# Routing of a top-2-of-8 expert layer: router products, transposes of h and x, two-part lists of rows

**Trace summary.** The page is one execution under the profiler, slowest core; times in us unless marked ns, Lnnn a source line. Parts: engine busy times, 40 slices in busy tenths (PEclk is TensorE's granted clock), DMA queues, the critical chain, the costliest instruction groups (busy, mean ns, idle before and its releaser), DMA issues.

```text
span 1642.2 us, 22971 instructions
## 1 busy us (share of the span) xinstructions
PE 1585.5 (97%) x7667; PEld 1324.2 (81%) x7668; DVE 1016.3 (62%) x1671; ACT 853.3 (52%) x1315; POOL 245.1 (15%) x296
## 2 busy tenths in 40 slices
PE   9999999999999999999999999999999999999990
PEld 6788888788888888888888887878788888888880
DVE  6656766654444433356567656746668889876665
ACT  5446664442323233234366643555557887865653
POOL 2004662000000000010046630000101110010102
PEclk9999999999999999999999999999999999999995
DMA  7432122323332333353321225166768999987774
GB/s 208 120 107 65 55 65 77 103 90 102 91 103 90 103 93 93 96 139 108 109 65 56 65 78 191 53 218 224 214 223 296 379 360 362 372 276 231 217 237 171
DMA packets 78968, 258.97 MB, mean 158 GB/s; under 512 B 12368, under 2 KB 12368, under 8 KB 78368
## 3 DMA queue, kind: packets, MB, share of 16 engines
q1 hardware_dynamic: 71488, 240.73, 44.6%
q0 software_dynamic: 7392, 17.12, 3.7%
HBM read 244.17 MB, written 9.47 MB: 154 GB/s over the span
## 4 chain that ended last, share of the span: by engine, by line
PE 87%; DVE 6%; issue 2%; DMA 2%; ACT 2%; ACTq 0%; SPq 0%; POOLq 0%; DVEq 0%; POOL 0%; PEldq 0%
PE ps L1395 17%; PE ps L1396 17%; PE ps L1397 17%; PE ps L1737 6%; PE ps L1739 6%; PE ps L1738 6%; PE ps L1735 4%; PE ps L1736 4%; PE ps L1577 2%; PE ps L1610 1%; DVE m_lo L982 1%; PE ps L1590 1%; PE ps L1609 1%; PE ps L1589 1%; PE ps L1717 1%
## 5 line engine op out<-in xcount | busy, mean ns | idle before, releaser
L982 DVE TENSOR_TENSOR m_lo<-m_raw,m_hi 128x1024 fp32r<-128x1024 f32 (+1 forms) x285 | 324.5, 1161 | 111.6 <-ACT m_hi L712 106.4
L712 ACT ACTIVATE m_hi<-m_raw 128x1024 fp32r<-128x1024 f32 (+1 forms) x285 | 284.5, 1010 | 167.0 <-PE ps L1736 131.1
L1395 PE MATMUL ps<-h_hi,w_hi 128*128 128x512 f32 x888 | 354.0, 399 | 1.6 <-DVE w_lo L977 1.6
L672 ACT ACTIVATE w_hi<-raw 128x1024 fp32r<-128x1024 f32 (+1 forms) x169 | 177.1, 1048 | 328.4 <-PE ps L1397 325.2
L1396 PE MATMUL ps<-h_lo,w_hi 128*128 128x512 f32 x888 | 346.8, 391 | 0.0
L1397 PE MATMUL ps<-h_hi,w_lo 128*128 128x512 f32 x888 | 346.6, 390 | 0.0
L977 DVE TENSOR_TENSOR w_lo<-raw,w_hi 128x1024 fp32r<-128x1024 f32 x137 | 165.6, 1209 | 135.4 <-ACT w_hi L672 134.7
L1397 PEld LDWEIGHTS ps<-h_hi,w_lo 128*128 128x128 f32 x888 | 166.7, 188 | 36.0
L1395 PEld LDWEIGHTS ps<-h_hi,w_hi 128*128 128x128 f32 x888 | 167.1, 188 | 28.0 <-issue 2.7
L1396 PEld LDWEIGHTS ps<-h_lo,w_hi 128*128 128x128 f32 x888 | 167.4, 189 | 25.9 <-issue 0.7
L1737 PE MATMUL ps<-m_hi,xt_hi 128*128 128x512 f32 (+1 forms) x384 | 145.2, 378 | 6.0 <-DVE m_lo L982 4.0
(11 more groups left out here) (254 smaller groups left out, 2895.0 us busy)
## 6 DMA issues: line engine op xcount, KB each, us to landing
m_raw<-moe_g SPq DMA_DIRECT2D x135, 512.0 KB, 5.5
m_raw<-moe_down SPq DMA_DIRECT2D x88, 512.0 KB, 4.7
raw<-w_in SPq DMA_DIRECT2D x68, 512.0 KB, 3.5
m_raw<-moe_g SPq DMA_DIRECT2D x64, 384.0 KB, 4.5
raw<-w_gu SPq DMA_DIRECT2D x44, 512.0 KB, 3.5
raw<-w_out SPq DMA_DIRECT2D x16, 512.0 KB, 3.6
raw<-w_down SPq DMA_DIRECT2D x16, 512.0 KB, 3.5
raw<-w_a SPq DMA_DIRECT2D x8, 512.0 KB, 3.5
```

Source lines behind the costliest of these rows:

```text
L672: A.activation(split_of(n, 0, cols)[0], raw[:, n % RAW, 0:cols], ACT.Copy).then_inc(hi_ready, 1)
L712: A.activation(m_hi[:, u % M_SPL, 0:cols], m_raw[:, u % M_RAW, 0:cols], ACT.Copy).then_inc(m_hi_ready, 1)
L982: V.tensor_tensor(m_lo[:, u % M_SPL, 0:cols], m_raw[:, u % M_RAW, 0:cols], m_hi[:, u % M_SPL, 0:cols].bitcast(F32), ALU.subtract).then_inc ...
L1395: E.matmul(ps[:, bank, :], wh, hi, start=first, stop=False)
```

**Old kernel.**

| | us |
|---|---|
| median of 3 runs | 1641.47 |
| lowest and highest | 1640.99 and 1643.70 |
| the profiled execution | 1643.94 |
| its span, first to last instruction | 1642.2 |
| PE busy, share of the span | 1585.5 (97%) |
| DVE busy | 1016.3 (62%) |
| ACT busy | 853.3 (52%) |
| mean granted TensorE clock | 0.986 |

**Computes.**

```python
def moe_swiglu(h, w_router, w_gate, w_up, w_down):
    logits = (h @ w_router).astype(jnp.float32)
    top_v, top_i = lax.top_k(logits, TOP_K)
    top_w = jax.nn.softmax(top_v, axis=-1)
    combine = jnp.sum(jax.nn.one_hot(top_i, N_EXPERTS, dtype=jnp.float32)
                      * top_w[..., None], axis=-2).astype(h.dtype)
    out = jnp.zeros_like(h)
    for e in range(N_EXPERTS):
        out = out + combine[..., e:e + 1] * swiglu(h, w_gate[e], w_up[e], w_down[e])
    return out
```

**Patch.**

- **Router.** The `hi` and `lo` parts of the router's 8 columns now stand side by side in one 16-column tile, and each block is two products: both parts times `h_hi`, both parts times `h_lo`. The result has 16 rows; DVE adds the halves with one more reduce. Only 8 of 128 columns of each block are split, so ACT and DVE handle 64 numbers a partition for this unit, not 1024. PE turns 16 rows of logits, not 128.
- **Rows.** ACT writes h in full precision (`h32`), one copy of 128x512 for each of the 8 blocks during the out projection (`H32_AT`): into the place of `gf_row` and into raw buffers that have become free. `turn_h` is 8 transposes of `h32` a tile, not 16 products. The first half of tile 0 is turned ahead of the logits. `ident_r` and its copy at the start are gone.
- **Lists.** The 16 columns of the first round are compared, summed and written first, and `lists_ready` counts them alone. The other 32 follow, and POOL waits for them behind the second expert's gather. `turn_x(0)` and `turn_x(1)` now stand ahead of the sum of the lists, `turn_x(2)` and `turn_x(3)` behind it. DVE waits for the last `turn_h` before it writes `row_hit`.
- **Banks.** The rows of slot 1 go to PSUM banks 4 and 5. The waits of `turn_rows` for the split of slot 0 are gone; in the loop the second turn waits for `at_lo_ready`. Six `keep_warm` products stand between the two turns ahead of the loop. A pass now starts when slot 0 is split and waits for slot 1 at its first product of slot 1.

The core of the diff:

```diff
-        ident_r = sb("ident_r", [P, P], F32R)
-        logits_T = y_stage[:, 0, 0:T]
+        logits_T = y_stage[0:2 * EXPERTS, 0, 0:T]
+        SOON = SLOTS * EXPERTS
+        H32_AT = ((0,), (1,), (), (), (2,), (3,), (4, 5, 6), (7,))
+        TURN_BANKS = (0, 4)
...
 ACT, out projection
+                    if layer == DEPTH - 1 and n + 2 == last:
...
+                        A.activation(router_parts()[0], router_raw, ACT.Copy).then_inc(hi_ready, 1)
...
+                        for k in H32_AT[u]:
...
+                            A.activation(h32(k), xs[:, k, :], ACT.Copy, scale=gains[:, gain_of(norm_i + 1), k:k + 1]).then_inc(h32_ready, 1)
...
 PE, transposes of h
-                for k in range(KD):
-                    out = ps[:, x_bank(t) + k // 4, (k % 4) * P:(k % 4 + 1) * P]
-                    E.matmul(out, h_hi[:, k, t * P:(t + 1) * P], ident_r[:], start=True, stop=False)
-                    mm = E.matmul(out, h_lo[:, k, t * P:(t + 1) * P], ident_r[:], start=False, stop=True)
+                for k in range(k0, k1):
+                    if t == 0:
+                        E.wait_ge(h32_ready, k + 1)
+                    tr = E.transpose(ps[:, x_bank(t) + k // 4, (k % 4) * P:(k % 4 + 1) * P], h32(k)[:, t * P:(t + 1) * P], ident[:])
...
 PE, router
-                mm = h_part(U_ROUTER, LOGIT_BANK, k, 3)
+                both = w_hi[:, U_ROUTER % SPL, k * P:k * P + 2 * EXPERTS]
+                E.wait_ge(h_lo_ready, 3 * KD + k + 1)
+                E.matmul(ps[0:2 * EXPERTS, LOGIT_BANK, :], both, h_hi[:, k, :], start=k == 0, stop=False)
+                mm = E.matmul(ps[0:2 * EXPERTS, LOGIT_BANK, :], both, h_lo[:, k, :], start=False, stop=k == KD - 1)
             mm.then_inc(unit_done, 1)
             mean_square(3)
-            E.wait_ge(ident_ready, 1)
+            turn_h(0, 0, 4)
...
 POOL
             gather(1)
+            pool.wait_ge(lists_ready, 2)
...
 PE, in the pass
-                        E.wait_ge(xt_lo_ready, i * 4 + (4 * first + 4))
+                        E.wait_ge(xt_lo_ready, i * 4 + (4 * first + 2))
...
+                            if u == 1:
+                                E.wait_ge(xt_lo_ready, i * 4 + (4 * first + 4))
...
+                                    if u == 0 and sl:
+                                        E.wait_ge(xt_lo_ready, i * 4 + (4 * first + 4))
...
+                                    else:
+                                        E.wait_ge(at_lo_ready, i * 6 + (6 * first + SLOTS + 2 * len(CHUNKS)))
```

More of the change, by code:

```diff
@@ L1187, in _ @@
                     n = n0 + U_OUT + u
-                    if layer == 0 or n + 2 <= last:
+                    if layer == DEPTH - 1 and n + 2 == last:
+                        V.wait_ge(hi_ready, last + 1)
+                        V.tensor_tensor(router_parts()[1], router_raw, router_parts()[0].bitcast(F32), ALU.subtract).then_inc(lo_ready, 1)
+                    elif layer == 0 or n + 2 < last:
                         split_lo(n + 2)
@@ L1247, in _ @@
             V.wait_ge(rinv_ready, 4)
-            link(V.tensor_tensor(lg, ps[:, 2, :].rearrange("p (t c) -> p t c", c=P)[:, :, 0:EXPERTS], each(rinv[:, 3, :]), ALU.mult))
+            halves_of = ps[:, 2, :].rearrange("p (t c) -> p t c", c=P)[:, :, 0:2 * EXPERTS].rearrange("p t (i e) -> p t e i", e=EXPERTS)
+            link(V.tensor_reduce(key, halves_of, AX.X, ALU.add))
+            link(V.tensor_tensor(lg, key, each(rinv[:, 3, :]), ALU.mult))
             def largest(values, chosen, top):
@@ L1292, in _ @@
             V.wait_ge(lists_summed, 1)
-            sums = ps[:, 2, 0:2 * LISTS].rearrange("p (c i) -> p c i", i=2)
-            V.tensor_scalar(lists[:, :, 0], sums[:, :, 0], float(PAD_H), None, ALU.add)
-            link(V.tensor_scalar(lists[:, :, 1], sums[:, :, 1], float(PAD_Y), None, ALU.add))
+            sums = ps[:, 2, 0:2 * SOON].rearrange("p (c i) -> p c i", i=2)
+            V.tensor_scalar(lists[:, 0:SOON, 0], sums[:, :, 0], float(PAD_H), None, ALU.add)
+            link(V.tensor_scalar(lists[:, 0:SOON, 1], sums[:, :, 1], float(PAD_Y), None, ALU.add))
             V.sem_inc(lists_ready, 1)
+            columns(SOON, LISTS)
+            entries(0, SOON, LISTS)
+            entries(1, SOON, LISTS).then_inc(places_ready, 1)
             V.wait_ge(gap_exp, 1)
@@ L1301, in _ @@
             link(V.tensor_tensor(r1[:, 5, :], r1[:, 4, :], r1[:, 3, :], ALU.mult))
+            V.wait_ge(lists_summed, 2)
+            later = ps[:, SUM_BANK, 0:2 * (LISTS - SOON)].rearrange("p (c i) -> p c i", i=2)
+            V.tensor_scalar(lists[:, SOON:LISTS, 0], later[:, :, 0], float(PAD_H), None, ALU.add)
+            link(V.tensor_scalar(lists[:, SOON:LISTS, 1], later[:, :, 1], float(PAD_Y), None, ALU.add))
+            V.sem_inc(lists_ready, 1)
             def turned_x(done, sl):
@@ L1699, in _, with sum_lists, turn_rows @@
             turn_h(3)
+            turn_x(0)
+            turn_x(1)
             keep_warm(6)
[L1702 to L1706, removed]
+            def sum_lists(bank, c0, c1, places):
+                for j in range(2 * TT):
+                    E.wait_ge(places_ready, places[j // TT])
+                    mm = E.matmul(ps[:, bank, 0:2 * (c1 - c0)], row_hit[:, j, :], entry_hit[:, j, c0:c1, :].rearrange("p c i -> p (c i)"),
+                                  start=j == 0, stop=j == 2 * TT - 1)
+                mm.then_inc(lists_summed, 1)
+            sum_lists(2, 0, SOON, (1, 2))
             E.wait_ge(counts_ready, 1)
-            for t in range(TT):
-                turn_x(t)
-            def turn_rows(done, sl, p16):
+            turn_x(2)
+            turn_x(3)
+            sum_lists(SUM_BANK, SOON, LISTS, (3, 3))
+            def turn_rows(sl, p16):
                 E.wait_ge(xg_in[sl], p16)
                 for k in range(KD):
-                    if sl and k % 4 == 0:
-                        E.wait_ge(xt_lo_ready, done + (k // 4 + 1))
-                    tr = E.transpose(ps[:, k // 4, (k % 4) * P:(k % 4 + 1) * P], xg[:, sl, k * P:(k + 1) * P], ident[:])
+                    tr = E.transpose(ps[:, TURN_BANKS[sl] + k // 4, (k % 4) * P:(k % 4 + 1) * P], xg[:, sl, k * P:(k + 1) * P], ident[:])
                     if k % 4 == 3:
@@ L1721, in _ @@
             keep_warm(12)
-            E.wait_ge(rows_copied, 2 * TT - 1)
-            turn_rows(0, 0, 16)
-            turn_rows(0, 1, 16)
+            E.wait_ge(rows_copied, 2 * TT)
+            turn_rows(0, 16)
+            keep_warm(6)
+            turn_rows(1, 16)
             E.wait_ge(tail_clear, 1)
```

54 lines of the change are left out of this document (37 added, 17 removed).

**After the run.** About level: a run takes 0.25% less time than it did.

The kernel after takes 1638.39 us (median of 8 runs, 1635.81 to 1639.77), the kernel before on the same chip 1641.51 (8 runs, 1639.44 to 1643.70). The medians are 3.1 us apart. The recorded ratio of the runs (it is not the ratio of the medians) is 0.9975, 95% interval 0.9966 to 0.9985, which is 2.5 to 5.6 us. 1635.2 was predicted: by the medians about half of the predicted gain of 6.3 us came, and 6.3 lies outside the interval. The profiled execution took 1638.35 us, its span is 1636.6 and its mean granted clock 0.988.

What follows compares the result with a forecast made beforehand. PE bounds the experts, whose start hung on the chain through the rows of h. Gather 2.75, slot 1's turn 0.9, loop entry 0.7 and clock 1.9 sum to 6.3 us: 1641.47 - 6.3 = 1635.2, range 1632.7 to 1639.9.

Steps and rivals of the forecast that it cites:

- I set the sum against the median: Last step: subtract 6.3 us from the median 1641.47, not from the profile's 1643.94, giving 1635.2.
- slot 1's turn: Ahead of the loop: at full clock the turn takes 1.06 us, not 1.98, 0.9 less.
- the start of the experts: First expert products: full clock instead of 0.50 from 1077.89 to 1081.75, 1.9 us less.
- Router: Router products: 16 instead of 24, ending near 1051.9, the full 1.8 us less.
- Picks and ranks: Routing behind the router: picks at 1056.75 against 1058.04, in_column at 1059.4 against 1061.00.
- DVE's new wait "costs nothing": DVE's wait for the last turn of h, ended by 1059.3, costs nothing.
- Lists and rows level: Ahead of the gather: rows written at 1063.8 to 1064.3, about level with lists at 1064.4.
- rival A: Routing, behind the stand for the picks: one 3.4 us clock drop, losing 1.7, so 1636.9; chance 0.20.
- a clock of 0.50 between 1056 and 1062: Routing in the profile after: a sign named beforehand that would show the forecast wrong.
- The gather: POOL's gather behind lists and rows: starts at 1065.2 instead of 1067.94, 2.75 us earlier.
- From the gather to the first product: Gather to loop: slot 1's turn 0.9 less, entry gain 0.7; first product about 1073.5, 4.4 earlier.
- rival C: Routing: transposes don't hold the clock, half from 1056; 2.2 us slower (chance 0.04) or 4.1 slower (0.05).

Runs made afterwards that it cites:

- both stands filled: Kernel before plus ten keep_warm: four ahead of slot 0's turn, six between the two turns; median 1641.61 us, ratio 0.9996.
- the stand filled: Kernel after plus eight keep_warm between turn_h(1) and the wait for the picks; median 1637.91 us, ratio 0.9977.
- the kernel with the sum first: Kernel after plus eight keep_warm ahead of the picks wait, and the first lists' sum ahead of all four turns of x; median 1636.67 us, ratio 0.9966.
- one more tile ahead of the picks: Kernel after with tile 2 of h turned ahead of the wait for the picks, keep_warm on either side; median 1637.44 us, ratio 0.9972.

**Why the prediction was half right.**

| | predicted | kernel after | kernel before, second profile |
|---|---|---|---|
| picks written (start) | 1056.75 | 1056.80 | 1058.56 |
| in_column | 1059.4 | 1059.44 | 1061.52 |
| lists ready | 1064.4 | 1065.2 | 1065.8 |
| gather starts | 1065.2 | 1066.10 | 1068.08 |
| first expert product | 1073.5 | 1073.92 | 1077.14 |
| the run | 1635.2 | 1638.35 | 1641.67 |

**The step that failed is the last one**, "I set the sum against the median". Of the 6.3 us, 2.8 were clock: 0.9 for slot 1's turn and 1.9 for the start of the experts. They were read from the one execution of the earlier trace rows, and against it the sum came nearly true: its span is 1642.2, that of after 1636.6, 5.6 less. But this execution took 1643.94 us, 2.5 over the median, because it had that drop. The second profile of before lies at the median and doesn't have it; its span is 2.3 shorter, so in time the drop was worth 2.3 rather than 2.8. Two more things say that it is rare enough to leave the median alone: the kernel before with both stands filled gained nothing, and 22 of 76 runs of the kernel before are above 1643.0. So at the median there was nothing to win back. Leaving the 2.8 out gives 1641.47 - 3.45 = 1638.0, measured 1638.39. The prediction had the clue, "the drops of the clock may differ among executions", and drew the wrong conclusion from it: a term of clock belongs to the time of its own execution, and 1643.94 - 6.3 = 1637.6 was the number to stand by. That 3.45 is so near the measured gain is in part luck: behind the picks the way to the gather gained less than the sum had it, and the way from the gather to the first product more.

The two profiles at their medians close the account: the first expert product is 3.2 us earlier (1077.14 to 1073.92), the span 3.3 shorter, the run 3.3 shorter. Nothing is lost or won behind the first product: it is 562.7 us to the end in after and 562.8 in the second profile of before. In the first profile, which had 0.50 at the start of the experts, it is 564.3, and in the three without a low clock at the first loop-back 560.4 to 561.3.

**What the clock does by itself** shows in the runs too. At a mean granted clock of 0.990, the highest that any run had, before took 1638.65 to 1639.83 us (8 runs in the two groups, mean 1639.3), and after 1635.81 and 1636.30 (2 runs, mean 1636.1): 3.2 less. With the clock nearly equal, the structure alone is worth about the 3.45 that the sum had for it (two runs only, and 0.001 of mean clock is worth some 1.6 us).

**Router: right.** Predicted 1.8, measured 1.71 (1053.68 to 1051.97); undone it costs 2.1. The last h_lo was ready at 1050.58 + 0.75 = 1051.33 against 1051.4, so the tail of DVE shrank as said. Executions differ by more than that agreement: in the six profiles with this router the mean square started between 1051.41 and 1052.59.

**Picks and ranks: right.** That they agree to 0.05 us in the table is luck: in the four other kernels that leave all the work up to the picks as it is, they were written between 1056.25 and 1057.37.

**DVE's new wait "costs nothing": the wait came, the cost did not.** It rested on the last turn of h ending at 1059.3, and the low clock moved that to 1060.4, so DVE stood 0.79 us. But DVE was still done 1.5 us before PE began the sum (1062.22, 1063.72), so nothing on the chain moved by it; once the clock held, the wait was gone too.

**Lists and rows level: wrong in the kernel after**, where the last write of rows had landed at about 1064.2 and the lists came at 1065.2, 0.8 late, through the low clock in the turns of h and x. With the clock at 1.00 (the stand filled) both came within 0.3 us, at 1063.4 and 1063.6. In the kernel after this part is rival A, 3.4 us at 0.50 as the prediction priced it; its price at the gather was 0.9, not 1.7, and the likely reason, not tested, is that part of the low stretch lay beside ACT's copies and the wait for them. "Wrong would be a clock of 0.50 between 1056 and 1062" was the right sign to name. That it comes in each execution is not so: the kernel with the router undone has the same stand of 1.83 us and no drop.

**The gather: 1.84 earlier in the first pair of profiles, 1.98 in the second**, not 2.75, for the 0.9 above. From the picks to the gather it is 9.90 us in the first profile of before, 9.52 in the second and 9.30 in after; the sum had 8.45.

**From the gather to the first product: better than said.** The sum had 0.7 for the entry. From POOL's start to the first product it is 9.06 us in the second profile of before (1068.08 to 1077.14) and 7.82 in after, 1.24 less; undoing the banks brings 1.1 of it back. PE's issue into the loop was 0.11 us, not 0.3, while ACT still stood 1.05 at it (at 1075.28), where nobody waited for it. One term of this part was set too early, without effect: slot 0's turn was put at an end of 1070.2, but slot 0's rows landed 4.54 us after POOL's start, which gives 1070.8.

**The rule that speaks against it** (rival C): refuted. The kernel after did lose its clock where C put it, but had it back in the middle of transposes, 3.4 us later. (The chances given for the rivals slower than before are 0.05, where 0.06 is written; 0.01 belongs to "same".)

**Parts undone one by one** cost 1.6 (banks), 2.1 (router) and 3.2 us (turns by products), 6.9 together, against 3.1 for the whole change. The intervals of the ratios of the first two touch that of the kernel after, so their sizes are rough. A likely reason why they don't add up is that each moves PE's work against the same waits, and the last one brings a longer low clock with it than any profile of before showed there. What the new order of lists and turns gives or costs alone is open: the kernel with the sum first is 1.7 better by its median, but its profile shows nothing of it at the first product.

**Open**: what decides in which executions the clock falls behind a given stand. The kernel before showed both at slot 1. Behind the stand of 1.83 us for the picks the clock fell in the kernel after and with the banks undone, and not with the router undone. No run here separates it; each kernel but the one before has a single profile. The Trainium skill, "TensorE: Matmul & The Clock Gate", Part 1, says that the window in which the chip looks at PE's activity runs freely and is not tied to the kernel, so that the same kernel can differ from run to run. That would fit both pairs; no run here shows it.

**What to carry to other kernels.**

What a clock drop costs counts in the mean only by the share of executions that have it, and in the median hardly at all if most executions don't. Before it goes into a sum, ask where the profiled execution lies in the spread of the times; if it lies above the median by about the price of one drop, this drop is probably not in the median. When two inputs of a gather are brought forward, each soon bounds what the other can give: with the lists ready 2.5 us earlier (1062.7 against 1065.2), the gather moved by 1.0, since the write of the rows was late next, and the first product by 0.4.

**What was not expected of the hardware.**

- The granted clock differs among executions of one kernel with the same waits: 1.98 or 1.09 us for the same eight transposes, and 1638.65 to 1645.80 us for the kernel before over 30 runs.
- With the turns of h made by products, PE was busy without a pause and stayed at 0.50 for 6.8 us. Being busy did not bring the clock back at once. The low stretch at slot 1 in the first profile of before was as long, about 1074.9 to 1081.75, with stands in it.
- The first loop-back of PE costs PE 2.2 to 3.0 us of standing in all ten profiles, and was followed by a low clock in seven of them, but not in those of the stand filled, the sum ahead and the router undone. In the second profile of before:

```profile
1160.46 0.49 PE L1737 MATMUL ps<-m_hi,xt_hi 128*128 128x512 f32 x1 [3.01 <-DVE m_lo L982]
```

- The write of the last rows of h took 2.6 us in the kernel after, 2.8 in the second profile of before and 4.3 where the four tiles followed one another most closely (one more tile ahead of the picks). In these runs a write that started earlier was not over earlier by the same amount.
